# Two gate vectors of a modulation summed on VectorE inside attention, with their weight pieces loaded in another order

### What is the reference?

```python
mod_lat = (silu_c @ w_ada[layer] + b_ada[layer])[:, None, :]        # (B, 1, 6D), D = 2048
sh1, sc1, gt1, sh2, sc2, gt2 = jnp.split(mod_lat, N_MOD, axis=-1)
h = modulate(rmsnorm(x, g1), sh1, sc1)
q, k, v, u = split_proj(h @ w_in)
...
attn = latent_attention(q, k, v, kc, vc)              # 12 query heads, 4 key heads, 2304 keys
four = fourier_mix(u, w_f)
x = x + gt1 * (jnp.concatenate([attn, four], axis=-1) @ w_out)
h2 = modulate(rmsnorm(x, g2), sh2, sc2)
x = x + gt2 * sq_relu_mlp(h2, w1, w2)
...
return rmsnorm(x, final_norm_g)
```

### What was edited?

The shift m = 3 stays on TensorE as it was. For the gates m = 2 and m = 5, VectorE multiplies each row block (128 x 2048) by the silu of its conditioning value per partition and adds it into an accumulator in 32-bit floats, 16 instructions a gate; a matmul with a matrix of ones then sums the partitions and spreads the result in one, four per gate as before. The pieces of m = 2 and m = 3 alternate, those of m = 5 follow, in a ring of three slots; GpSimd issues all 24 loads in one loop. The steps at which the items stand are fixed by hand. Three bias and accumulator buffers change places, and the conditioning's silu is computed once more in 32-bit floats.

```diff
-ADAORD = (2, 3, 5)
-NADA = 73
+STREAM = [(m, p) for p in range(8) for m in (2, 3)] + [(5, p) for p in range(8)]
...
 def ada_ticks():
-    out = []
-    for m in ADAORD:
-        out += [('mm', m, kc) for kc in range(16)] + [('row', m, 0)]
-        if m == 3:
-            out += [('sel', m, 0)]
-        else:
-            for jb in range(4):
-                out += [('bc', m, jb), ('add', m, jb)]
-            out += [('nil', m, 0)]
+    out = {29 + 5 * kc: ('mm', 3, kc) for kc in range(16)}
+    out[105], out[107] = ('row', 3, 0), ('sel', 3, 0)
+    for m, k in ((2, 108), (5, 206)):
+        for jb in range(4):
+            out[k + 3 * jb], out[k + 3 * jb + 1] = ('bc', m, jb), ('add', m, jb)
+    return out
+
+
+def sum_ticks():
+    out = {24 + 5 * kc: (2, kc) for kc in range(16)}
+    out.update({122 + 5 * kc: (5, kc) for kc in range(16)})
     return out
...
-        if k >= 16 and (k - 15) * NADA // (NSTEP - 16) > (k - 16) * NADA // (NSTEP - 16):
-            if ia < len(ada):
-                plan[k].append(('ada',) + ada[ia])
-                ia += 1
+        if k in sums:
+            plan[k].append(('sum',) + sums[k])
+        if k in ada:
+            plan[k].append(('ada',) + ada[k])
         elif flips and not is_open:
...
-        ADA2 = [AV(base + i * 8 * KB, 8 * KB, BF16).rearrange("p (a n) -> p a n", a=2) for i in range(4)]
+        ADA2 = [AV(base + i * 8 * KB, 8 * KB, BF16).rearrange("p (a n) -> p a n", a=2) for i in (2, 3, 0)]
+        BG2 = AV(base + 8 * KB, 8 * KB)
...
                 e.wait_ge(d_b7, t7)
                 e.wait_ge(l_selr, 16)
-                e.matmul(PS(7), lhsT=SELR[:, a, :], rhs=MODROW2, start=True, stop=True).then_inc(p_b7, 1)
+                e.wait_ge(d_sum, 16 if m == 2 else 32)
+                e.matmul(PS(7), lhsT=SELR[:, 2, :], rhs=(GT1 if m == 2 else GT2)[:, a * 512:(a + 1) * 512], start=True, stop=True).then_inc(p_b7, 1)
...
+        def dve_sum(e, m, kc, t7):
+            i = STREAM.index((m, kc // 2))
+            acc, done = (GT1, 0) if m == 2 else (GT2, 16)
+            src, c = ADA2[i % 3][:, kc % 2, :], csil[:, kc:kc + 1]
+            e.wait_ge(l_adb[i % 3], 16 * (i // 3 + 1))
+            if kc == 0:
+                e.wait_ge(a_silu, 2)
+                e.wait_ge(d_b7, t7)
+                e.wait_ge(p_b6, 3)
+                e.tensor_scalar(out=acc, in0=src, scalar1=c, scalar2=None, op0=ALU.mult).then_inc(d_sum, 1)
+            else:
+                e.wait_ge(d_sum, done + kc)
+                e.scalar_tensor_tensor(out=acc, in0=src, scalar=c, in1=acc, op0=ALU.mult, op1=ALU.add).then_inc(d_sum, 1)
...
+        def pool_stream(e, i):
+            m, p = STREAM[i]
+            if i == 2:
+                e.wait_ge(p_vp, 1)
+            if i >= 3:
+                mo, po = STREAM[i - 3]
+                if mo == 3:
+                    e.wait_ge(p_adb, po + 1)
+                else:
+                    e.wait_ge(d_sum, 16 * (mo // 5) + 2 * po + 2)
+            pool_ada(e, m, p, ADA2[i % 3], l_adb[i % 3])
+
         def pool_attention(e):
             e.wait_ge(p_qk, NQK)
-            pool_ada(e, ADAORD[0], 2, ADA2[2], l_adb[2])
-            pool_ada(e, ADAORD[0], 3, ADA2[3], l_adb[3])
+            for i in range(24):
+                pool_stream(e, i)
             for k in range(NSTEP):
                 for it, t6, t7 in PLAN[k]:
-                    if it[0] == 'ada' and it[1] == 'mm' and it[3] % 2:
-                        i = ADAORD.index(it[2]) * 8 + it[3] // 2
-                        if i + 4 < 24:
-                            e.wait_ge(p_adb, i + 1)
-                            pool_ada(e, ADAORD[(i + 4) // 8], (i + 4) % 8, ADA2[i % 4], l_adb[i % 4])
                     if it[0] == 'fetch':
...
         def pool_mlp(e):
-            e.wait_ge(p_adb, 24)
+            e.wait_ge(d_sum, 32)
             pool_w(e, 1, w_out[:, 512:1024])
+            e.wait_ge(d_b7, N7)
             pool_w(e, 0, w_out[:, 1024:1536])
```

More of the change, by code:

```diff
@@ L70, in attention_plan @@
 def attention_plan():
-    ada, four = ada_ticks(), four_ticks()
+    ada, sums, four = ada_ticks(), sum_ticks(), four_ticks()
     plan = [[] for _ in range(NSTEP)]
-    flips, hold, ia, i4, is_open, ended = [], 0, 0, 0, False, False
+    flips, hold, i4, is_open, ended = [], 0, 0, False, False
     for k in range(NSTEP):
@@ L107, in attention_plan @@
     plan[-1].append(('flip', NUNIT - 1))
-    assert ended and ia == len(ada) and not flips
+    assert ended and not flips
     t6, t7, out = 0, 0, []
@@ L186, in build_program @@
         fcol = AV(o, 72); o += 72
+        csil = AV(o, 64); o += 64
         dcol = AV(o, 64); o += 64
@@ L278, in build_program @@
         l_adk = [sem('l_adk%d' % i) for i in range(3)]
-        l_adb = [sem('l_adb%d' % i) for i in range(4)]
+        l_adb = [sem('l_adb%d' % i) for i in range(3)]
         l_wb = [sem('l_wb%d' % i) for i in range(2)]
@@ L298, in build_program @@
         p_s, a_pt, p_pv, d_on = sem('p_s'), sem('a_pt'), sem('p_pv'), sem('d_on')
-        p_b6, d_b6, p_b7, d_b7, p_adb = sem('p_b6'), sem('d_b6'), sem('p_b7'), sem('d_b7'), sem('p_adb')
+        p_b6, d_b6, p_b7, d_b7, p_adb, d_sum = sem('p_b6'), sem('d_b6'), sem('p_b7'), sem('d_b7'), sem('p_adb'), sem('d_sum')
         p_o, d_oacc = sem('p_o'), sem('d_oacc')
@@ L327, in b7_full @@
         def b7_full(m, a):
-            return {2: 3 + a, 3: 7, 5: 8 + a}[m]
+            return {3: 3, 2: 4 + a, 5: 8 + a}[m]
         def norm_ahead(t):
@@ L551, in pe_ada2 @@
             if what == 'mm':
-                i = ADAORD.index(m) * 8 + a // 2
+                i = STREAM.index((m, a // 2))
                 if a == 0:
@@ L555, in pe_ada2 @@
                 if a % 2 == 0:
-                    e.wait_ge(l_adb[i % 4], 16 * (i // 4 + 1))
+                    e.wait_ge(l_adb[i % 3], 16 * (i // 3 + 1))
                 ins = pe_modulation(e, m, a, 7, ADA2, i)
@@ L739, in act_tokens @@
             e.activation(out=STP[:, :, 0:2], in_=ccol_t.rearrange("p (k r) -> p k r", r=2), func=AF.Silu).then_inc(a_silu, 1)
+            e.activation(out=csil, in_=ccol_t.rearrange("p (k r) -> p k r", r=2)[:, :, 0], func=AF.Silu).then_inc(a_silu, 1)
             act_norm_x(e, 0)
@@ L1051, in dve_attention @@
                             ins.then_inc(d_b7, 1)
+                    elif it[0] == 'sum':
+                        dve_sum(e, it[1], it[2], t7)
                     elif it[0] == 'ada':
@@ L1054, in dve_attention @@
                         if what == 'row':
-                            e.wait_ge(p_adb, 8 * (ADAORD.index(m) + 1))
+                            e.wait_ge(p_adb, 8)
                             e.tensor_copy(out=MODROW2, in_=PS(7)).then_inc(d_b7, 1)
@@ L1060, in dve_attention @@
                         elif what == 'add':
-                            g = (GT1 if m == 2 else GT2)[:, a * 512:(a + 1) * 512]
+                            ca = slice(a * 512, (a + 1) * 512)
                             e.wait_ge(p_b7, b7_full(m, a))
                             e.wait_ge(l_gt[0 if m == 2 else 1], 16)
-                            e.tensor_tensor(out=g, in0=PS(7), in1=g, op=ALU.add).then_inc(d_b7, 1)
+                            e.tensor_tensor(out=(GT1 if m == 2 else GT2)[:, ca], in0=PS(7), in1=(GT2 if m == 2 else BG2)[:, ca], op=ALU.add).then_inc(d_b7, 1)
                     elif it[0] == 'four':
@@ L1232, in pool_qk @@
                     e.dma_start(out=ALT, in_=alt_d[:, :]).then_inc(l_alt, 16)
[L1233 to L1236, removed]
                 if t == 7 and cb == 0:
@@ L1338, in sp_attention @@
             e.wait_ge(d_on, 2 * 3)
-            e.dma_start(out=GT1, in_=bgate_d[:, 0, :]).then_inc(l_gt[0], 16)
-            e.wait_ge(d_on, 2 * 11)
-            e.dma_start(out=GT2, in_=bgate_d[:, 1, :]).then_inc(l_gt[1], 16)
+            e.dma_start(out=GT2, in_=bgate_d[:, 0, :]).then_inc(l_gt[0], 16)
+            e.wait_ge(p_vp, 1)
+            e.dma_start(out=BG2, in_=bgate_d[:, 1, :]).then_inc(l_gt[1], 16)
             for k in range(NSTEP):
@@ L1461, in _consts @@
             sel8[32 * j + r, 2 * j + r] = 1.0
-        selr[32 * j, j, :] = 1.0
+        if j < 2:
+            selr[32 * j, j, :] = 1.0
+    selr[:, 2, :] = 1.0
     _CONST_CACHE.update(rope=rope, dft=dft, alt=alts, fold=folds, orders=orders, cc=cc, sc=sc, sel8=sel8, selr=selr, ident=np.eye(128, dtype=f))
```

### What did one profiled run look like?

How to read it: one execution, slowest core, us unless ns; L and a number is a source line. 1 busy time by engine, 2 the same in 40 slices (tenths; PEclk the granted TensorE clock), 3 DMA queues, 4 the chain that set the end, 5 groups by cost and what they waited for, 6 DMA issues and landing times.

```text
span 1700.0 us, 26184 instructions; the slowest of 8 cores (1691.2 to 1700.0 us)
## 1 busy us (share of the span) xinstructions
PE 1567.8 (92%) x9135; PEld 789.2 (46%) x9286; DVE 681.8 (40%) x1072; ACT 594.8 (35%) x1078; POOL 428.5 (25%) x253
## 2 busy tenths in 40 slices
PE   0389989999999999998999999999999999999997
PEld 0145434445666666444444444444444444444443
DVE  0278465563232222365233333333333333333327
ACT  1164046567888787006311111111111111111133
POOL 1001145452100010040404422443144313441230
PEclk9799999999999999999999999999999999999999
DMA  9999998776936678634535254444635363526514
GB/s 158 183 272 227 165 162 149 137 128 106 174 76 120 116 149 143 171 50 63 87 59 90 51 98 78 72 70 79 99 51 86 63 100 60 89 51 99 103 47 173
DMA packets 92446, 189.39 MB, mean 111 GB/s; under 512 B 4128, under 2 KB 65312, under 8 KB 88608
## 3 DMA queue, kind: packets, MB, share of 16 engines
q0 software_dynamic: 78112, 142.65, 51.9%
q1 hardware_dynamic: 14208, 45.06, 8.1%
HBM read 321.95 MB, written 8.39 MB: 194 GB/s over the span
## 4 chain that ended last, share of the span: by engine, by line
PE 81%; DMA 9%; DVE 3%; issue 3%; ACT 2%; POOL 1%; another core or an unknown queue 0%; POOLq 0%; DVEq 0%; ACTq 0%; SPq 0%
PE psum L696 26%; PE psum L677 24%; PE psum L449 6%; DMA arena<-w_ada 6%; PE psum L531 6%; PE psum L655 5%; PE psum L546 5%; PE psum L391 3%; DMA arena<-w_in 2%; PE psum L339 1%; PE psum L357 1%; ACT arena L722 1%; DMA arena<-w 1%; POOL arena L1270 1%; ACT arena L815 1%
## 5 line engine op out<-in xcount | busy, mean ns | idle before, releaser
L1140 DVE TENSOR_TENSOR arena<-psum,arena 128x512 f32<-128x512 f32 x480 | 309.4, 686 | 540.9 <-PE psum L696 523.7
L696 PE MATMUL psum<-arena 128*128 128x512 bf16 x2008 | 449.1, 379 | 3.0 <-POOL arena L1270 0.9
L677 PE MATMUL psum<-arena 128*128 128x512 bf16 x2006 | 448.9, 379 | 2.2
L1270 POOL TENSOR_TENSOR arena<-arena 128x2048 bf16<-128x2048 bf16 x64 | 261.6, 4112 | 221.1 <-DMA arena<-w 221.1
L696 PEld LDWEIGHTS psum<-arena 128*128 128x128 bf16 x2048 | 200.4, 98 | 242.7 <-issue 2.4
L677 PEld LDWEIGHTS psum<-arena 128*128 128x128 bf16 x2048 | 200.1, 98 | 241.3
L844 ACT ACTIVATE arena<-psum 128x512 f32<-128x512 f32 x128 | 75.4, 589 | 662.3 <-PE psum L677 628.7
L815 ACT ACTIVATE arena<-psum 128x768 bf16<-128x768 f32 x288 | 227.2, 810 | 47.0 <-PE psum L531 36.9
L449 PE MATMUL psum<-arena 128*128 128x512 bf16 x653 | 152.4, 384 | 5.8 <-DVE arena L935 4.0
L531 PE MATMUL psum<-arena 128*128 128x384 bf16 x576 | 141.7, 327 | 8.9 <-ACT arena L775 3.7
L546 PE MATMUL psum<-arena 128*128 128x129 bf16 x1728 | 145.8, 221 | 0.3 <-ACT arena L815 0.3
(11 more groups left out here) (117 smaller groups left out, 957.1 us busy)
## 6 DMA issues: line engine op xcount, KB each, us to landing
arena<-w_ada POOLq DMA_DIRECT2D x48, 1024.0 KB, 13.5
arena<-w POOLq DMA_DIRECT2D x24, 2048.0 KB, 16.3
arena<-x_own SPq DMA_DIRECT2D x16, 1024.0 KB, 11.3
arena<-w_in POOLq DMA_DIRECT2D x6, 2048.0 KB, 18.7
arena<-w POOLq DMA_DIRECT2D x8, 1536.0 KB, 12.2
arena<-x_oth SPq DMA_DIRECT2D x8, 1024.0 KB, 8.1
arena<-w_out POOLq DMA_DIRECT2D x4, 2048.0 KB, 23.3
out<-arena SPq DMA_DIRECT2D x16, 512.0 KB, 3.0
```

The source lines that it names most:

```text
L677: ins = e.matmul(PS(a_item(b, j, tg) % 4), lhsT=WB[b % 2][:, kc, j * 128:(j + 1) * 128], rhs=h2T[:, kc, tg * 512:(tg + 1) * 512], start=kc ...
L696: ins = e.matmul(PS(b0 + ci), lhsT=A2T[b % 2][:, j, t * 128:(t + 1) * 128], rhs=W2C[b % 2][j][:, cb * 512:(cb + 1) * 512], start=n == 0, s ...
L1140: e.tensor_tensor(out=ACC[t][:, ca], in0=PS(b0 + ci), in1=ACC[t][:, ca], op=ALU.add).then_inc(d_bacc, 1)
L1270: e.tensor_tensor(out=W2C[b % 2][j], in0=W2C[b % 2][j], in1=GT2, op=ALU.mult).then_inc(g_w2, 1)
```

### How long did it take before?

| what | value |
|---|---|
| time, median of 3 (range) | 1705.34 us (1704.15 to 1705.47) |
| profiled execution: its time / span of its slowest core | 1701.57 us / 1700.0 us |
| attention, first to last score matmul (line 531) | 395.4 to 671.9 us |
| stretch 396 to 676 us: PE / ACT / DVE busy | 262.85 / 230.18 / 76.80 us |
| last load of `w_ada` issued / last matmul on it | 604.8 / 632.1 us |

### What was expected?

The prediction took TensorE with its extras to mostly set attention's pace, above a ScalarE floor of 248 us. Its terms, -7 (TensorE's relief) + 4 (sums) + 11 (loads) = +8 us, gave 1713 us, range 1699 to 1727.

### Did it help?

New time over old: 1.0105, so slower.

The time went from 1705.4 to 1723.3 us, a ratio of 1.0105 (95% interval 1.0085 to 1.0125): slower by 17.9 us. The profiled execution took 1723.13 us, with a span of 1721.6 us on its slowest core. Ratios, and the times of the experiments, leave out executions in which the cores of one die ran at a lower granted clock; one of the four executions of the changed kernel was of this kind and took 1857.85 us.

The account below looks back on a forecast made before the run.

Parts of the forecast that it names:

- Direction and mechanism: Whole kernel: 8 us slower, mainly from the order of the loads in attention; chance 0.58 of slower by over 0.2%.
- the load term: Attention to step 104: two pieces need 11.8 us, ten steps last 9.6; waits of 2 us per ten steps, some 11 us.
- The ring of three slots: Attention's weight loads: three slots, not four, each free only when its second row block is consumed; no size of its own.
- The sums on VectorE: Attention: 32 sums, at most 2.8 us each, make TensorE wait when ahead of an eviction; about 4 us in all.
- TensorE's relief: Attention: 32 of 48 row blocks leave TensorE, 12.8 us at most, counted as 7 us because they overlap their neighbours.
- The prediction's floor of 0.86 us a step: Attention: ScalarE's exponentials keep a step from falling below 0.86 us for long, 248 us over 288 steps.
- The way to the other side: Attention: loads hide, sums fall between evictions, 8 us of TensorE's work come off: 1697 us; faster by over 0.2% had chance 0.24.

### Why was the prediction half right?

The main cause of the 17.9 us is the order and pace of the weight loads. Sixteen pieces of 1 MB are used between steps 24 and 104 of attention's 288 steps, and they don't arrive so fast: this stretch grew from 79.2 to 100.8 us with the DMA engines full, and with half the bytes per piece, all else left in place, it fell back to 80.2 us and the kernel to 1705.1 us, level with before (ratio 1.0003). Whether the engines or the memory that all eight cores read from set the rate, no run separates.

- *Direction and mechanism: right.* The forecast was 8 us slower, because the loads of two modulations side by side would set the pace and TensorE and VectorE would wait for them in order. The chain of waits from 421 to 520 us lies for 50.8% of its length on these loads, and halving the bytes removed 20.6 of its 21.6 us.

- *The step that failed: the size of the load term, "some 11 us"; it was 21.6.* The prediction took 5.9 us of all engines for a piece, from 157 GB/s at a share of 0.88, so 11.8 us for two pieces that ten steps of 9.6 us use. For the thirteen pieces after the first three its own figures give 14 us, not 11. And that traffic was not all of one kind. In 421 to 494 us before the change, the eight pieces (8.39 MB) had 68.5% of 73 us, 6.25 us each, while a bias of 1.05 MB on the other queue had 4.3%, 3.1 us. These are the two rows:

```profile
q0 software_dynamic: 2179, 8.39, 68.5%
q1 hardware_dynamic: 144, 1.05, 4.3%
```

  The weight loads read 32-bit floats and write bf16, so they read two bytes for each byte counted; the bias is a plain copy, and a MB of it took half the engine time. That the bytes read are the reason is argued from these two rows; no run loads the pieces without the conversion. The mixture made the pieces look cheaper. After the change a piece took 6.6 us (13.65 MB in 94.9% of 90 us). Two need 13.1 us where ten steps last 9.6, which is 3.5 us lost per ten steps, not 2; over thirteen pieces that is 23 us. The stretch also holds both bias loads, 6.4 us of the engines, which the prediction left out; with the second of them moved later the stretch fell by 2.3 us, to 98.5. The two don't simply add. Counted in engine time as a whole, 13 x 6.6 + 6.4 = 92 us from the first refill at 428.9 us lead to 521 us: the last of the thirteen pieces, issued at 507.2 us, landed 12.3 us later, at 519.5, and the exponential of step 104 was done at 523.4 us on that core, where the slowest core before had it at 499.3.

- *The ring of three slots: a wrong emphasis.* The prediction named the slots beside the rate. With four slots, the first two pieces some 10 us earlier, the second bias late and the second gate spread later, the engines stayed full (93.2% and 3.7%), a load took longer to land (17.9 against 12.7 us), the stretch only fell to 92.0 us, by 8.8, about the engine time of one piece and part of a bias, and the kernel stayed 11.9 us above before.

- *The sums on VectorE, "about 4 us": right in size partly by luck, and not in place.* The 4 us were meant for all 32 sums. With the sums cut from 2.34 to 0.48 us each, the stretch of the second gate's sums went from 99.7 to 95.1 us, so 16 sums cost 4.6 us there. The stretch of the first gate did not change (100.8 and 100.9), and with the loads halved too it was 80.8 against 80.2 us, so the other 16 cost nothing to be seen. In the kernel's time the same cut showed only 0.7 us with the full loads (1722.6 us), but took it from 1.0003 to 0.9975 of before with the halved ones. The cost is a short eviction that stands behind a sum. In the timeline at 570 us of the kernel after, the sum that starts at 568.19 keeps a copy of 0.35 us waiting, and TensorE after it for 0.87 us:

```profile
568.19 2.34 DVE L1053 SCALAR_TENSOR_TENSOR arena<-arena 128x2048 f32<-128x2048 bf16 x1
568.53 0.33 PE L627 MATMUL psum<-arena 128*128 128x128 bf16 x3 [0.38 <-DVE arena L1096]
...
570.45 0.35 DVE L1100 COPY arena<-psum 128x384 bf16<-128x384 bf16 x1
...
571.05 0.38 PE L585 MATMUL psum<-arena 128*128 128x512 bf16 x1 [0.87 <-DVE arena L1100]
```

- *TensorE's relief, "7 us": about 6.* The last stretch, steps 200 to 279, went from 75.2 to 69.9 us, and with short sums the one before it from 95.7 to 95.1: 5.9 us together (7.2 when the exponentials themselves are counted), where the busy time taken away was up to 12.8. The first stretch got no relief at all, since the shift's matmuls moved into it where the first gate's had been (15 row blocks, 14 before). The last one lost 11 row blocks of weights and 12 Fourier matmuls that the plan moved forward. The one before it lost 20 row blocks and gained 8 Fourier matmuls; why this gave back only 0.6 us is open. In the last stretch ScalarE mostly sets the pace now: there it waited for score matmuls 3.7 us in 6 waits (612 to 700 us after), where it had waited 10.7 us in 29 (582 to 676 us before), and it runs six exponentials without a gap, 0.81 us each:

```profile
ACT arena L815 <- PE psum L531: 10.7, 29, 0.8
```

```profile
ACT arena L820 <- PE psum L534: 3.7, 6, 0.8
```

```profile
659.25 4.88 ACT L820 ACTIVATE arena<-psum 128x768 bf16<-128x768 f32 x6
```

  The prediction's floor of 0.86 us a step, read from four exponentials in 3.45 us, was therefore a little high; the 79 steps from 200 to 279 took 67.0 us, 0.85 us each, when the exponentials themselves are counted.

- *The sum as measured:* -5.9 + 4.6 + 21.6 = +20.3 us, against +17.9 in the time and +21.6 between the two profiled spans. The profiled execution before took 1701.57 us, 3.8 below the median of its kernel, so the two spans lie further apart than the two times; the table's sum is of medians over cores of one execution each.

- *The way to the other side, 1697 us with loads as fast as they are used.* With half the bytes and the sums in full the kernel is level with before (1.0003), with half the bytes and short sums it takes 1700.8 us (0.9975). So loads of half the size left this design with no measurable gain, because the sums take back most of what TensorE saves. Those runs keep one wait of nearly 5 us for the first refill; what the kernel would take without any wait for loads is not shown.

- *Pace instead of bytes:* with the alternating pieces seven steps apart and not five, the later items moved back to fit and nothing cut, the kernel is 0.2% above before (1.0009 to 1.0032), with the first stretch at 85.8 us. TensorE still waited 8.1 us for loads.

### What carries over to other kernels?

Before two streams of weights are interleaved, count for each kind of load the engine time per byte it writes, from its own queue's row, and compare it with the time between uses; a mean GB/s over plain and converting loads makes the converting ones look cheap. When the engines are full, another slot buys the head start of one piece and then makes each load land later; fewer bytes or a slower pace help more. A long instruction on an engine that is not the busiest (VectorE was busy for 40.26 of the 60 us from 540 us) still costs what the short evictions behind it make the busy engine wait.

### What was not expected?

TensorE's granted clock fell after the waits. Before the change it was 1.00 in every 12 us from 408 to 672 us; after it, it was 0.76 and 0.81 in the 24 us around TensorE's wait of 6.9 us for a load, and 0.72 from 504 to 516 us, around waits of 2.1 and 1.7 us:

```profile
432.00:444.00 12.00, 5.14 (x52) 3.78 (x51) 3.31 (x5) 4.13 (x6) 1.43 (x2) 0.76 1.02 191
444.00:456.00 12.00, 11.08 (x100) 8.48 (x98) 6.14 (x10) 7.91 (x10) 0.71 (x1) 0.81 1.04 162
```

In the timeline a pair of score matmuls took 0.49 us before that wait and 0.85 us behind it, as at the lower of the clock's two levels (1.2 GHz, not 2.4):

```profile
435.32 0.49 PE L534 MATMUL psum<-arena 128*128 128x384 bf16 x2
...
443.01 0.62 PE L342 MATMUL psum<-arena 128*32 128x512 bf16 x4 [6.86 <-DMA arena<-w_ada]
...
445.35 0.85 PE L534 MATMUL psum<-arena 128*128 128x384 bf16 x2
```

No run separates what this costs. As long as the next load is late anyway, slower matmuls only fill the wait. The second of the two spells fits this: such pairs took 0.82 to 0.85 us from 508 to 512 us, yet the last of the thirteen pieces landed only at 519.5 us, and the matmul on it began at 519.8 us. That the cost is small in the whole stretch is argued from this and not shown.
